# A hybrid encoder's Delta-net solve moved within the first duo, with identity products, an earlier half load and the mixers' residual sum on VectorE

## The diff under test

- The solve of the second duo starts within `phase_c(0)`: one step before the first `keep`, then 20, 10 and 8 operations after the first three. VectorE, and no longer GpSimd, does the second duo's two masked transpositions.
- `phase_c` issues 3 (first duo) or 6 (second duo) products with the identity before it waits for the inverse.
- The mixers' projections start their own accumulation; VectorE adds alpha times X to PSUM into X, takes the statistics there, and the normalization reads X. The experts keep their residual by products; those of the second token block move from the router stage to ahead of the two gathers of the expert stage.
- In the pooling and attention layers, the half of M that the projection does not read is loaded with expert weights from its head on; the other half after its last product.

```diff
--- before.py
+++ after.py
@@ -30,6 +30,7 @@
 LN_EPS = 1e-5
+ALPHA = (2.0 * DEPTH) ** 0.25
@@ -238,9 +239,12 @@
-def prefetch_third(k, eng, layer):
-    gu, wd = third_buffers(k)
-    load_gate_up(k, eng, layer, 2, gu, gate_up_loaded(k, "third_"))
+def prefetch_third_gate_up(k, eng, layer):
+    load_gate_up(k, eng, layer, 2, third_buffers(k)[0], gate_up_loaded(k, "third_"))
+def prefetch_third_down(k, eng, layer):
+    wd = third_buffers(k)[1]
     for b in range(2):
@@ -423,7 +427,7 @@
         act.wait_ge(s["ln_scale_ready"].h, s["ln_scale_ready"].at(t + 1))
-        nc.scalar.activation(k.SC[:, t * D:t * D + HALF], k.bank[2 * t][:, :], ACT.Identity, bias=k.small[:, 12 * t:12 * t + 1],
+        nc.scalar.activation(k.SC[:, t * D:t * D + HALF], k.X[:, t, 0:HALF], ACT.Identity, bias=k.small[:, 12 * t:12 * t + 1],
                              scale=rstd[:, t:t + 1]).then_inc(s["xn_ready"].h, 1)
@@ -450,18 +454,19 @@
         dve.wait_ge(s["out_done"].h, s["out_done"].at(t + 1))
-        nc.vector.bn_stats(stats[:, 0:6], k.bank[2 * t][:, :]).then_inc(chain.h, 1)
-        n[0] += 1
-        if t == 1:
-            dve.wait_ge(s["out_done"].h, s["out_done"].at(3))
-        link(nc.vector.bn_stats(stats[:, 6:12], k.bank[2 * t + 1][:, :]))
+        for h in range(2):
+            if t == 1 and h == 1:
+                dve.wait_ge(s["out_done"].h, s["out_done"].at(3))
+            half = k.X[:, t, h * HALF:(h + 1) * HALF]
+            link(nc.vector.scalar_tensor_tensor(half, half, ALPHA, k.bank[2 * t + h][:, :], ALU.mult, ALU.add))
+            link(nc.vector.bn_stats(stats[:, 6 * h:6 * h + 6], half))
         link(nc.vector.bn_aggr(mv[:, 2 * t:2 * t + 2], stats))
...
             .then_inc(s["ln_scale_ready"].h, 1)
-        nc.vector.tensor_scalar(k.SC[:, t * D + HALF:t * D + D], k.bank[2 * t + 1][:, :], mv[:, 2 * t:2 * t + 1],
+        nc.vector.tensor_scalar(k.SC[:, t * D + HALF:t * D + D], k.X[:, t, HALF:D], mv[:, 2 * t:2 * t + 1],
                                 rstd[:, t:t + 1], ALU.subtract, ALU.mult).then_inc(s["xn_ready"].h, 1)
@@ -485,6 +490,12 @@
+def residual_half(k, t, h):
+    return k.nc.tensor.matmul(k.bank[2 * t + h][:, :], k.alphaI, k.X[:, t, h * HALF:(h + 1) * HALF],
+                              start=True, stop=False, skip_group_check=True)
@@ -498,13 +509,12 @@
     out_done = k.sem("out_done")
-    residual(k)
     pe.wait_ge(w_loaded.h, w_loaded.at(16))
...
                 last = nc.tensor.matmul(k.bank[2 * t + h][:, :], k.XT[:, c, t * P:(t + 1) * P],
-                                        WO[:, c, h * HALF:(h + 1) * HALF], start=False, stop=(c == NC - 1),
+                                        WO[:, c, h * HALF:(h + 1) * HALF], start=(c == 0), stop=(c == NC - 1),
                                         skip_group_check=True)
@@ -561,7 +571,6 @@
             nc.tensor.matmul(k.bank[6][:, 2 * NE:3 * NE], k.ones, m[:, 1, :], start=False, stop=True).then_inc(placed.h, 1)
-            residual(k, [1])
@@ -912,7 +921,9 @@
         def _(pe):
+            residual_half(k, 1, 0)
             L.gather(pe, 0, 0)
+            residual_half(k, 1, 1)
             L.gather(pe, 0, 1)
@@ -1051,7 +1062,8 @@
-def project_and_norm(k, WO, w_loaded, layer, loads):
+def project_and_norm(k, WO, w_loaded, layer, loads, last_loads):
@@ -1060,7 +1072,7 @@
             sp.wait_ge(out_done.h, out_done.at(3))
-            prefetch_third(k, sp, layer)
+            last_loads(k, sp, layer)
@@ -1186,7 +1198,11 @@
         grouped.close(4)
-    project_and_norm(k, WO, w_out, layer, lambda sp: load_down(k, sp, layer, 1, k.WD[1], k.sem("wd_loaded1")))
+    def loads(sp):
+        load_down(k, sp, layer, 1, k.WD[1], k.sem("wd_loaded1"))
+        prefetch_third_gate_up(k, sp, layer)
+    project_and_norm(k, WO, w_out, layer, loads, prefetch_third_down)
     w_in.close(16)
@@ -1447,7 +1463,11 @@
     bias_loaded.close(16 * KVH)
-    project_and_norm(k, WO, w_out, layer, lambda sp: load_gate_up(k, sp, layer, 1, k.WGU[1], gate_up_loaded(k, "", 1)))
+    def loads(sp):
+        load_gate_up(k, sp, layer, 1, k.WGU[1], gate_up_loaded(k, "", 1))
+        prefetch_third_down(k, sp, layer)
+    project_and_norm(k, WO, w_out, layer, loads, prefetch_third_gate_up)
     w_in.close(16)
@@ -1800,14 +1820,14 @@
+        def kept(part, towards):
+            a = T["steps"][part, BLK - 1:BLK]
+            return bass.AP(a.tensor, a.offset, [list(a.ap[0]), [towards, BLK], [-towards, BLK]])
...
         def _(pool):
-            def kept(part, towards):
-                a = T["steps"][part, BLK - 1:BLK]
-                return bass.AP(a.tensor, a.offset, [list(a.ap[0]), [towards, BLK], [-towards, BLK]])
@@ -1831,11 +1851,8 @@
             turn("out", 0)
-            turn("in", 1)
             wait(pool, "s_done", 2)
             nc.gpsimd.memset(T["Y"][1], 0.0).then_inc(s["y_zero"].h, 1)
-            wait(pool, "y_zero", 2)
-            turn("out", 1)
@@ -1978,6 +1995,12 @@
+                if d == 0:
+                    wait(pe, "z_ready", PAIRS - 1)
+                else:
+                    wait(pe, "of_ready", 2 * d)
+                keep_clock(k, (3, 6)[d], 6)
                 wait(pe, "inverse_in", 64 * d + 64)
@@ -1987,11 +2010,6 @@
                     wait(pe, "vk_ready", 2 * d + r + 1)
-                    if r == 0:
-                        if d == 0:
-                            wait(pe, "z_ready", PAIRS - 1)
-                        else:
-                            wait(pe, "of_ready", 2 * d)
                     for i, pp, x in FOUR:
@@ -2028,7 +2046,7 @@
                                                 k.M[:, 1024 * c + h * HALF:1024 * c + (h + 1) * HALF],
-                                                start=False, stop=(c == NC - 1), skip_group_check=True)
+                                                start=(c == 0), stop=(c == NC - 1), skip_group_check=True)
                     if half == 1 and (t == 1 or h == 1):
@@ -2263,6 +2280,10 @@
                     wait(dve, "blocks_in", 64 * (d + 1))
+                    if d == 1:
+                        nc.vector.tensor_tensor(T["LB"][96:128, :].rearrange("p (i j) -> p i j", i=BLK),
+                                                T["BLK"][96:128, :].rearrange("p (i j) -> p j i", i=BLK),
+                                                kept(slice(96, 128), 1), ALU.mult).then_inc(s["turned_in"].h, 1)
                     wait(dve, "turned_in", d + 1)
@@ -2284,6 +2305,11 @@
                     nc.vector.memset(bass.AP(a.tensor, a.offset, [list(a.ap[0]), [BLK + 1, BLK]]), 1.0).then_inc(s["solved"].h, 1)
+                    if d == 1:
+                        wait(dve, "solved", 2)
+                        nc.vector.tensor_tensor(T["BLK"][64:96, :].rearrange("p (i j) -> p i j", i=BLK),
+                                                T["LB"][64:96, :].rearrange("p (i j) -> p j i", i=BLK),
+                                                kept(slice(64, 96), -1), ALU.mult).then_inc(s["blocks_turned"].h, 1)
                 ops.append(end)
@@ -2407,8 +2433,10 @@
                 wait(dve, "y_zero", d + 1)
-                for step in range(NB - 1):
+                ahead(solving, 1)
+                for step, room in enumerate((20, 10, 8)):
                     keep(d, False, step)
+                    ahead(solving, room)
                 decay_first(d, 0)
```

## The computation

```python
for i in range(DEPTH):
    kind, j = i % N_MIXERS, i // N_MIXERS
    if kind == 0:
        h = gated_deltanet_mixer(x, ...)
    elif kind == 1:
        h = windowed_gqa_mixer(x, ...)
    else:
        h = multiscale_pool_mixer(x, ...)
    x = _layer_norm(DEEPNORM_ALPHA * x + h, ln_g[i, 0], ln_b[i, 0])
    f = grouped_moe(x, router_w, router_b, moe_w_gate[i], moe_w_up[i], moe_w_down[i])
    x = _layer_norm(DEEPNORM_ALPHA * x + f, ln_g[i, 1], ln_b[i, 1])

# inside _chunk_gated_delta: a unit lower triangular system for each head, direction and chunk
m = jnp.where(strict, kk * gamma, 0.0) * beta[..., :, None]
tri = m + jnp.eye(c, dtype=F32)
sol = lax.linalg.triangular_solve(tri, rhs, left_side=True, lower=True, unit_diagonal=True)
```

## The kernel as it stood

| | |
|---|---|
| median of 3 runs | 1843.52 us (1842.53 to 1847.83) |
| profiled execution | 1843.9 us, span 1842.1 us |
| mean granted TensorE clock | 0.966 |
| TensorE matmul busy | 1644.6 us (89%) |
| VectorE busy | 583.5 us (32%) |
| ScalarE busy | 419.2 us (23%) |
| GpSimd busy | 71.0 us (4%) |
| moved by DMA | 507.63 MB, mean 276 GB/s |

### One profiled run, no edit

How to read it: one execution, slowest core, us unless ns; L and a number is a source line. 1 busy time by engine, 2 the same in 40 slices (tenths; PEclk the granted TensorE clock), 3 DMA queues, 4 the chain that set the end, 5 groups by cost and what they waited for, 6 DMA issues and landing times. The chain is left out here.

```text
span 1842.1 us, 20231 instructions
## 1 busy us (share of the span) xinstructions
PE 1644.6 (89%) x7875; PEld 916.5 (50%) x7875; DVE 583.5 (32%) x1694; ACT 419.2 (23%) x1081; POOL 71.0 (4%) x61
## 2 busy tenths in 40 slices
PE   6897698999989899998979999988899869899996
PEld 5787574333337544333337533333688766433332
DVE  0666633111121542111123311111258563411112
ACT  1574132101012322110110210100367412211011
POOL 1001100000000000000000000000001100000000
PEclk9998899999999999999999999999999889999998
DMA  8703059999996338999989599998661225999995
GB/s 217 206 18 86 21 203 359 381 393 397 393 386 228 118 114 323 393 397 393 393 325 329 195 390 393 397 393 314 170 176 27 74 97 204 347 393 397 393 392 196
DMA packets 276572, 507.63 MB, mean 276 GB/s; under 512 B 29785, under 2 KB 98761, under 8 KB 276474
## 3 DMA queue, kind: packets, MB, share of 16 engines
q1 hardware_dynamic: 271258, 487.41, 73.2%
q0 software_dynamic: 5216, 18.88, 2.6%
HBM read 495.73 MB, written 10.52 MB: 275 GB/s over the span
## 5 line engine op out<-in xcount | busy, mean ns | idle before, releaser
L732 PE MATMUL bank<-WGU,SC 128*64 128x512 f32 x1536 | 339.2, 594 | 2.7 <-ACT SC L784 2.7
L732 PEld LDWEIGHTS bank<-WGU,SC 128*64 128x64 f32 x1536 | 107.6, 137 | 211.0 <-issue 207.5
L766 PE MATMUL bank<-WD,SC 128*64 128x512 f32 x640 | 148.6, 597 | 17.3 <-ACT SC L793 12.4
L840 DVE COPY XT<-bank 64x512 f32<-64x512 f32 x128 | 88.1, 689 | 227.7 <-PE bank L766 226.8
L789 ACT ACTIVATE SC<-bank 128x256 f32<-128x256 f32 x64 | 24.6, 384 | 476.8 <-PE bank L732 476.8
L732 PE MATMUL bank<-M,SC 128*64 128x512 f32 x512 | 120.6, 624 | 12.9 <-DMA M<-moe_w_up 12.9
L777 PE MATMUL bank<-XT,SC 128*128 128x512 f32 x256 | 117.9, 603 | 5.9 <-DVE XT L840 5.9
L834 DVE TENSOR_TENSOR SC<-SC,bank 128x256 f32<-128x256 f32 x64 | 26.6, 416 | 283.4 <-ACT SC L789 283.4
L1670 PE MATMUL bank<-XT,WGU 128*128 128x256 f32 x384 | 91.1, 396 | 11.7 <-ACT WGU L2070 11.7
L1670 PE MATMUL bank<-XT,M 128*128 128x256 f32 x384 | 87.9, 388 | 13.5 <-PEq L154 9.9
L766 PE MATMUL bank<-M,SC 128*64 128x512 f32 x384 | 89.7, 598 | 9.3 <-ACT SC L793 9.3
(11 more groups left out here) (266 smaller groups left out, 2049.9 us busy)
## 6 DMA issues: line engine op xcount, KB each, us to landing
WGU<-moe_w_gate SPq DMA_DIRECT2D x96, 1024.0 KB, 14.6
WGU<-moe_w_up SPq DMA_DIRECT2D x96, 1024.0 KB, 14.4
WD<-moe_w_down SPq DMA_DIRECT2D x40, 2048.0 KB, 17.6
M<-moe_w_down SPq DMA_DIRECT2D x24, 2048.0 KB, 18.7
M<-moe_w_gate SPq DMA_DIRECT2D x32, 1024.0 KB, 16.3
M<-moe_w_up SPq DMA_DIRECT2D x32, 1024.0 KB, 15.3
M<-a_w_in SPq DMA_DIRECT2D x24, 512.0 KB, 6.4
WGU<-a_w_in SPq DMA_DIRECT2D x24, 512.0 KB, 6.3
```

The lines of the kernel that those rows point to most:

```text
L732: last = k.nc.tensor.matmul(k.bank[6][64 * c:64 * c + 64, :], self.T["XG"][:, kk, 64 * b:64 * b + 64], weights[:, kk, :, 256 * c:256 * c + ...
L766: last = k.nc.tensor.matmul(k.bank[7][64 * c:64 * c + 64, :], self.T["HT"][:, f % 2, f // 2, :], weights[:, f, 512 * c:512 * c + 512], sta ...
L840: last = self.k.nc.vector.tensor_copy(self.T["Y"][64 * b:64 * b + 64, 512 * c:512 * c + 512], self.k.bank[7][64 * c:64 * c + 64, :])
```

## Measured

New time over old: 0.9894, so faster.

| | before | after |
|---|---|---|
| median | 1843.55 us (4 runs, 1842.53 to 1847.83) | 1825.97 us (4 runs, 1821.93 to 1828.67) |
| ratio | | 0.9894, 95% interval 0.9875 to 0.9914 |
| profiled execution | 1843.9 us | 1821.93 us |

The medians lie 17.6 us apart; the ratio makes it 19.5 us, with an interval from 16 to 23 us. In the later runs beside the experiments the kernel before had medians of 1845.57 us (19 runs) and 1843.73 us (13 runs). The profiled execution of after is the fastest of its four, so what its stages add up to, 22.0 us, is 2 to 4 us more than the typical gain.

What follows compares the result with a forecast made beforehand. In both Delta-net layers TensorE was taken to wait on a chain of VectorE, GpSimd and the DRAM copy. Delta-net 19, residual sum -3, router stage 2.5 and early load 7 gave 25 us: 1818.5 us, range 1806 to 1831 us.

Steps and rivals of the forecast that it cites:

- The main step: Second duo of both Delta-net layers: earlier solve (6 us) and VectorE's transposition (1.5 us) cut TensorE's wait by 7.5 us per layer.
- the early load: Pooling and attention layers: loading half of M sooner removes about 7 us of TensorE's 12.9 us wait for expert weights.
- the router stage: Moving the second residual block out of it starts the expert stage some 0.6 us sooner per layer, 2.5 us won.
- the loss by the residual sum: Mixers' projections: 3.5 us won in each of two layers, less 8.8 us and 1 us of cooling, 3 us lost.
- The clock: Both duos of the Delta-net layers: identity products shorten TensorE's remaining idle time, valued at 2 us per layer.
- VectorE's extra passes: Normalization: four extra passes of 0.70 us, about three of which lengthen it by 2.2 us in each of four layers.
- cooling: Part of the residual sum's cost in the mixers: 1 us lost.
- The other side: Solve delays VectorE's copies in first duo, weight loads absorb the rest, longer normalizations remain: 1850 us; slower 0.03.

## Looking back

### Why the prediction was right

The prediction was 1818.5 us, a gain of 25 us, with a range of 1806 to 1831 us and faster at 0.92. The kernel took 1826.0 us, within the range, and 1.06% less than before (0.88 to 1.25%). The main step held. Two smaller gains, of the early load and of the router stage, were put too high, and so was the loss by the residual sum; these errors in part cancel. (The terms add up to 25.5 us, which the prediction writes as 25.)

**The main cause is the earlier solve.** The step: in each of the two Delta-net layers TensorE waits 15.05 us for the second duo's inverse; 39 of the solve's operations fit into waits that VectorE has in the first duo, and with the transposition moved to VectorE the wait loses 7.5 us per layer, 15 us in all. With this part alone the wait fell to 6.98 us and the kernel took 0.9921 of the time before (0.9900 to 0.9943), 14.6 us less. With everything but this part the kernel took 0.9979 (0.9963 to 0.9995), so the part is worth 15 to 16 us out of the changed kernel as well. Inside it, with this part alone, the substitution ended 5.9 us sooner, where 6 us had been put. VectorE's transposition of 32x1024 elements took 1.94 us, not 1.3 us, so the move from GpSimd gave about 1 us, not 1.5 us. The wait lost 8.1 us, more than the 7.5 us, but only because TensorE came to it 1.6 us later, held up by VectorE's copies that now stand behind solve operations: the second duo's first product came 6.5 us sooner in layer 0, and the two duos together took 6.8 us less there and 6.2 us less in layer 3. These 13 us are what the traces show of the 14.6 us, whose interval is 10.5 to 18.5 us; that it came so close to 15 us is in part luck.

**The clock.** The step: the identity products, by shorter idle time on TensorE, give 2 us per layer, 4 us in all. Alone they gave 4.6 us (ratio 0.9975, 0.9960 to 0.9991). In the traces they shortened the two duos by 3.2 us in layer 0 and 2.7 us in layer 3, on top of the earlier solve. Before, sixteen matmuls behind the wait took 3.78 us; with the products ahead of them, ending 1.6 us or less before the inverse, they took 1.95 to 2.05 us, and the granted clock from 213 to 229 us rose from 0.61 to 1.00. The Trainium skill, "TensorE: Matmul & The Clock Gate", section "What's actually happening", knows two states, 1.2 GHz when idle and 2.4 GHz when busy; the trace agrees, with durations that differ by a factor of 1.9. The products need the earlier solve to work in the second duo: alone they ended 10.58 us ahead of the inverse and the sixteen matmuls still took 3.46 us; with the solve the gap was 1.5 us and they took 2.05 us. What they gave alone came mostly from the first duo, which ran at the full clock, and by it from the solve, which ended 1.9 us sooner.

**The half load of M was over-valued; this is the largest miss.** The step: 4 MB of expert weights asked for sooner in two layers remove 7 us of TensorE's 12.9 us of waits for weights. Alone the load brought 2.4 us (ratio 0.9987, 0.9975 to 0.9999). TensorE's waits for expert weights over the whole span were 11.3 us with the early load alone and 14.9 us in the changed kernel; in three kernels that leave the loads as they were (with the earlier solve, with the identity products, with both) they were 9.3 to 9.7 us. So the early load did not remove them, and about half of the 7 us that it was to win was gone without it: the 12.9 us were those of one execution. Why a head start of 4 MB brings so little stays open. The issuing queue waited 30.8 us for TensorE to free buffers in layer 1's expert stage with the early load, against 25.1 us before, which would fit a head start that ends in a full buffer; but with the earlier solve alone, and no early load, it waited 29.8 us. What the traces do show is small: without the early load the expert stage of layer 2 took 235.8 to 237.6 us, with it 235.4 us.

**The router stage shows no gain by the moved products.** The step: 2.5 us won, since VectorE can begin the expert stage sooner. It did begin sooner: between VectorE's last operation of the router stage and its first of the expert stage 0.55 us were idle in layer 1, and 1.42 us before. But the moved product now stood ahead of the gather, and it took 1.7 us in layer 1, where the next one took 1.0 us. From the second router product to the second gather layer 1 took 14.87 us, and 13.89 us before; layer 2 took 14.5 us, and 13.8 us before. Other executions differ by more than that: the five kernels without the move took 13.6 to 15.8 us in these two layers, the three with it 14.5 to 16.2 us. No gain of 0.6 us per layer can be seen in this, and no loss either; the part was not run by itself.

**The residual sum on VectorE was about neutral, where 3 us had been put as lost.** With it put back on TensorE the kernel took 0.9905 of the time before (0.9885 to 0.9924), against 0.9894 (0.9875 to 0.9914). The difference lies within the interval; its sign is open. The term that was mis-sized is VectorE's extra passes: the prediction let them lengthen the normalization by 2.2 us in each of four layers, 8.8 us in all. In the two Delta-net layers the first token block's normalization, from VectorE's first pass to TensorE's transposition of its result, grew from 3.23 to 4.83 us, and the second's by 0.24 us. In the attention and pooling layers only the 0.24 us came up: there TensorE still had projection products to do and did not wait for the first block.

In return the 3.5 us of products fell away there: pooling's projection took 28.4 us in place of 31.9 us, but attention's 31.1 us, as 2.8 us of it went to the lower clock in that execution. In layer 0 the stretch from the duos' end to the router product grew from 33.6 to 36.6 us: 1.6 us by VectorE's passes and 1.8 us by matmuls at the lower clock (the prediction had put 1 us of cooling for all layers), less 0.4 us, since the removed products had filled a wait of much the same length for ScalarE. What I had missed as well is that with the residual on TensorE the router stage of the Delta-net layers waited for the queue that issues four loads, 8.6 us for them and 6.0 us with the sum on VectorE, so a part of VectorE's extra time was hidden, 1.6 us in layer 0 and 1.3 us in layer 3.

The scaling that follows the sum became a little cheaper by its move from PSUM to SBUF, 0.54 us in place of 0.80 us for 128x512 elements; the Trainium skill, "VectorE: DVE Perf Modes", section "Why PSUM operands drop a tier", says that fp32 reads from PSUM don't get the double rate that a single source in SBUF gets, and the trace agrees in direction.

**The other side did not come.** The strongest way to 1850 us was that solve operations delay VectorE's copies, for which TensorE waits in the first duo, and that the weight loads absorb the rest. The delay of the copies is there. It made TensorE's part of layer 0's first duo 1.5 us longer with the earlier solve alone, and 2.9 us longer in the changed kernel than in the changed kernel without the earlier solve. It falls into the time that TensorE waits for the inverse anyway, and the inverse was still 7.0 us sooner with the earlier solve alone.

**What stays open.** The profiled execution of the changed kernel is 22.0 us faster than that of the kernel before, and 9.2 us of this lie between the first router product of layer 1 and that of layer 2 (328.7 us, and 338.0 us before), far from the Delta-net. Pooling's projection has 3.4 us of it; another 3.2 us are the change of stages behind layer 1's experts, where TensorE was idle for 1.88 us, and for 5.13 us before. The kernel with the residual kept shows 1.89 us as well; the six others show 4.7 to 5.2 us, the one with everything but the solve among them. No run isolates it. The gains of single parts, 14.6 + 4.6 + 2.4 us, add up to more than 19.5 us, which their intervals allow.

### What to carry to other kernels

When an engine waits for a long serial chain on another engine, look at the other engine's own idle gaps before the chain starts: here 38 operations of about 0.2 us and one transposition went in between copies. The inverse was ready 7.0 us sooner and the product that waits for it came 6.5 us sooner. Count such a gain by that product's start and not by the wait ahead of it, which fell by 8.1 us because TensorE also came to it 1.6 us later. Size such a move by when the chain can start (its input had landed by 178.7 us, and it ran from 191.5 us) and not by how busy the engine is. An earlier load is not worth its length by itself: 4 MB asked for sooner in two layers brought 2.4 us. And a wait in one profile is not yet a wait to be won: TensorE's 12.9 us for weights were 9.3 to 9.7 us in three other kernels that changed nothing in the loads.

### What the runs showed of the hardware

- A masked transposition of 32x1024 float32 elements takes 1.95 us on VectorE and 2.87 us on GpSimd; an ordinary pass of VectorE over 128x1024 elements takes 1.23 us. The transposition reads one operand with a stride of 32 elements; that this is why it is slower was not tried by itself.
- Issuing one and the same 1 MB load took 5.08 us or 2.57 us of the queue's time. That it depends on how many loads are still under way is my reading of the order of the issues, and was not tried by itself.
- The lower clock falls on different stages in different executions: the 48 matmul instructions at the head of attention's projection took 20.8 us in the profiled executions of the seven other kernels and 23.6 us in that of the changed one. With the half load alone it was the eight residual products ahead of them that took 6.37 us, and 3.67 us in the kernel before, with the same code there.
